# A new static order of block, tail, attention and readout steps in a two-group decoder trunk on eight cores

**Profiler page.** The page is one execution under the profiler, slowest core; times in us unless marked ns, Lnnn a source line. Parts: engine busy times, 40 slices in busy tenths (PEclk is TensorE's granted clock), DMA queues, the critical chain, the costliest instruction groups (busy, mean ns, idle before and its releaser), DMA issues.

```text
span 852.1 us, 34436 instructions; the slowest of 8 cores (842.7 to 852.1 us)
## 1 busy us (share of the span) xinstructions
PE 773.8 (91%) x15876; PEld 693.4 (81%) x15876; DVE 490.9 (58%) x813; ACT 428.8 (50%) x795; POOL 110.5 (13%) x217
## 2 busy tenths in 40 slices
PE   3979999998998999998998999797789999999995
PEld 2778888887887988887987898686579898989874
DVE  5465456465365466456567545835756565656666
ACT  4873463652373463662743731433555364545465
POOL 1070140140140140140130020121000000000000
PEclk9889999999698999999999999999999999999998
DMA  8640030030030030030012224004336757565752
GB/s 224 185 101 21 5 101 5 4 102 4 3 101 4 4 101 5 4 102 5 3 52 79 77 64 103 3 20 150 127 117 182 213 167 205 172 206 170 226 161 79
DMA packets 49564, 77.88 MB, mean 91 GB/s; under 512 B 4331, under 2 KB 35980, under 8 KB 49420
## 3 DMA queue, kind: packets, MB, share of 16 engines
q1 hardware_dynamic: 47376, 74.84, 29.6%
q10 hardware_dynamic: 2044, 0.84, 0.5%
HBM read 74.41 MB, written 1.64 MB: 89 GB/s over the span
## 4 chain that ended last, share of the span: by engine, by line
PE 74%; DVE 14%; ACT 5%; issue 5%; DMA 1%; SPq 0%; POOL 0%; ACTq 0%; DVEq 0%
PE pre_ps L495 8%; PE pre_ps L580 6%; PE pre_ps L496 6%; PE pre_ps L497 6%; PE pre_ps L1674 5%; PE pre_ps L1677 5%; PE pre_ps L1678 5%; PE pre_ps L1706 4%; PE pre_ps L1709 4%; PE pre_ps L1710 4%; DVE pre_up L1034 2%; DVE pre_xs L1070 2%; DVE pre_ax L1036 2%; PE pre_ps L642 2%; PE pre_ps L553 2%
## 5 line engine op out<-in xcount | busy, mean ns | idle before, releaser
L495 PE MATMUL pre_ps<-pre_h_hi,pre_w_hi 128*128 128x256 f32 x576 | 183.7, 319 | 10.3 <-DVE pre_vz L969 4.7
L497 PE MATMUL pre_ps<-pre_h_hi,pre_w_lo 128*128 128x256 f32 x576 | 166.3, 289 | 1.5 <-issue 1.5
L496 PE MATMUL pre_ps<-pre_h_lo,pre_w_hi 128*128 128x256 f32 x576 | 166.7, 289 | 0.8 <-issue 0.8
L495 PEld LDWEIGHTS pre_ps<-pre_h_hi,pre_w_hi 128*128 128x128 f32 x576 | 113.0, 196 | 20.9 <-DVE pre_vz L969 4.9
L496 PEld LDWEIGHTS pre_ps<-pre_h_lo,pre_w_hi 128*128 128x128 f32 x576 | 114.1, 198 | 2.3 <-issue 2.3
L497 PEld LDWEIGHTS pre_ps<-pre_h_hi,pre_w_lo 128*128 128x128 f32 x576 | 113.8, 198 | 0.9 <-issue 0.9
L2008 DVE TENSOR_TENSOR w_first<-raw,w_first 128x1024 fp32r<-128x1024 f32 x55 | 67.0, 1220 | 30.2 <-ACT w_first L1793 30.2
L1793 ACT ACTIVATE w_first<-raw 128x1024 fp32r<-128x1024 f32 x55 | 57.8, 1054 | 41.6 <-PE pre_ps L1674 38.5
L580 PE MATMUL pre_ps<-pre_xs,pre_ax 32*32 32x32 f32 x5120 | 57.7, 196 | 17.3 <-DVE pre_ax L1036 8.9
L580 PEld LDWEIGHTS pre_ps<-pre_xs,pre_ax 32*32 32x32 f32 x5120 | 51.1, 108 | 26.8 <-DVE pre_ax L1036 14.9
L750 ACT ACTIVATE pre_shifted<-pre_ps,par 128x256 f32<-128x256 f32 x72 | 33.9, 471 | 68.9 <-PE pre_ps L497 66.7
(11 more groups left out here) (310 smaller groups left out, 1820.7 us busy)
## 6 DMA issues: line engine op xcount, KB each, us to landing
raw<-in_w_ff_up SPq DMA_DIRECT2D x32, 512.0 KB, 3.8
raw<-in_w_ff_down SPq DMA_DIRECT2D x32, 512.0 KB, 4.5
pre_xt<-in_x_t SPq DMA_DIRECT2D x32, 256.0 KB, 3.7
pre_xt<-in_w_in SPq DMA_DIRECT2D x11, 512.0 KB, 4.2
raw<-in_w_out SPq DMA_DIRECT2D x8, 512.0 KB, 5.7
raw<-in_w_gate SPq DMA_DIRECT2D x8, 512.0 KB, 4.4
pre_kkr<-in_x SPq DMA_DIRECT2D x6, 512.0 KB, 3.9
pre_cum<-in_x SPq DMA_DIRECT2D x6, 512.0 KB, 4.8
```

The source lines that it names most:

```text
L495: T.matmul(dst, wh, hi[:, k, :], start=(k == 0), stop=False)
L496: T.matmul(dst, wh, lo[:, k, :], start=False, stop=False)
L497: mm = T.matmul(dst, wl, hi[:, k, :], start=False, stop=(k == DK - 1))
```

**Starting point.**

| what | before |
|---|---|
| time, median of 2 runs (lowest to highest) | 870.37 us (869.45 to 871.29) |
| time of the profiled execution | 854.21 us |
| its span, slowest core (all cores) | 852.1 us (842.7 to 852.1) |
| PE, DVE, ACT, POOL busy | 91%, 58%, 50%, 13% |
| share of the chain of waits on PE, DVE, ACT | 74%, 14%, 5% |
| mean granted clock of the cores | 0.964 to 0.977 |

**Computes.**

```python
h = rms_norm(x, norm_mix_g)
z = h @ w_in                                   # 1024 x 2560 columns
zs = token_shift(z[..., :RWKV_COLS], mu_shift) # z + (prev - z) * mu
r, k, v, xw, xa, xg = split(zs)
decay = exp(-exp(-softplus(-(w0 + tanh(xw) @ w_up)) - 0.5))
a = sigmoid(a0 + xa @ a_up); g = sigmoid(xg) @ g_up
kk = normalize(k * k_k); k = k * (1 + (a - 1) * k_a)
for t in tokens:                               # 8 heads of 64 x 64 state
    sa = state @ -kk_t
    state = state * w_t + sa (kk_t * a_t)^T + v_t k_t^T
    y = state @ r_t
rwkv_out = (group_norm(y) + bonus) * g
swa_out = sliding_window_attention(zq, zk, zv, sinks, rel_bias)   # window 128
x = x + concat(rwkv_out, swa_out) @ w_out
x = x + square(relu(rms_norm(x) @ w_ff_up)) @ w_ff_down
x = x + rms_norm(p @ ple_proj) * sigmoid(x @ ple_gate)
return rms_norm(x, final_norm_g)
```

**Modification.** The tables that fix the order get new positions: where lora0 to lora3, inv and norm stand among the pieces of the projection, at which step ScalarE, VectorE and GpSimd do each of their block steps, and where the steps of `TAIL` and `MIX` stand in the weaving. `weave`, the steps themselves, their waits and the buffers are as they were. A larger first number in `TAIL` and `MIX` puts a step later; steps with one number stand next to each other.

```diff
--- before.py
+++ after.py
@@ -178,8 +178,8 @@
 
 
 PIECES = 6
-BEHIND = {1: ["lora0"], 2: ["lora1"], 3: ["lora2"], 4: ["lora3"], 5: ["inv", "norm"]}
-PRE_STEPS = [step for i in range(len(PRE_F)) for step in [(f"z{i}", r) for r in range(PIECES)] + [(job, 0) for job in BEHIND.get(i, [])]] + [("end", 0)]
+BEHIND = [((3, 0), "lora0"), ((3, 0), "lora1"), ((4, 1), "lora2"), ((4, 5), "lora3"), ((5, 3), "inv"), ((5, 5), "norm")]
+PRE_STEPS = [step for i in range(len(PRE_F)) for r in range(PIECES) for step in [(f"z{i}", r)] + [(job, 0) for at, job in BEHIND if at == (i, r)]] + [("end", 0)]
 K_OF_PIECE = np.array_split(range(DK), PIECES)
 LOWS = 4
 
@@ -189,15 +189,16 @@
 
 
 PRE_PE = [job for job, r in PRE_STEPS if r == (PIECES - 1 if job[0] == "z" else 0) and job not in ("inv", "end")]
-BLOCK_ACT = [((1, 0), "mu0"), ((1, 1), "tanh"), ((1, 2), "lz_hi"), ((2, 0), "mu1"), ((2, 1), "sw0"), ((2, 2), "av0"), ((2, 4), "kk_sq0"),
-             ((3, 0), "mu2"), ((3, 1), "sw1"), ((3, 2), "av1"), ((3, 3), "kk_sq1"), ((4, 0), "mu3"), ((4, 1), "sw2"), ((4, 2), "av2"), ((4, 3), "kk_sq2"),
-             ((5, 0), "mu4"), ((5, 1), "sw3"), ((5, 2), "av3"), ((5, 3), "kk_sq3"), ((6, 0), "mu5"), ((6, 0), "ends"), ((6, 0), "p_exc"), ((6, 1), "p_inv"),
-             ((6, 2), "ak"), ((6, 3), "high0"), ((6, 4), "ascale"), ((6, 5), "high1"), ((7, 0), "mu6"), ((7, 2), "high2"), ((7, 4), "high3"),
-             ((8, 0), "mu7"), ((8, 2), "sum0"), ((8, 3), "sum1"), ((8, 6), "mu8")]
-BLOCK_DVE = [((1, 1), "zs0"), ((1, 3), "lz_lo"), ((2, 1), "zs1"), ((3, 1), "zs2"), ((4, 1), "zs3"), ((4, 3), "guess"), ((5, 1), "zs4"), ((5, 3), "cum"),
-             ((6, 1), "zs5"), ((6, 1), "q"), ((6, 2), "alpha"), ((6, 3), "scale0"), ((6, 3), "scale1"), ((6, 3), "kp"), ((6, 4), "scale2"), ((6, 4), "scale3"), ((6, 5), "beta"),
-             ((7, 0), "scale4"), ((7, 1), "zs6"), ((7, 1), "scale5"), ((7, 2), "scale6"), ((7, 3), "scale7"), ((8, 1), "zs7"), ((8, 6), "zs8"), ((8, 6), "edge")]
-BLOCK_POOL = [((4, 1), "mean"), ((4, 5), "rinv"), ((6, 4), "low0"), ((7, 0), "low1"), ((7, 2), "low2"), ((7, 4), "kappa"), ((7, 5), "low3")]
+BLOCK_ACT = [((0, 1), "mu0"), ((1, 0), "tanh"), ((1, 3), "lz_hi"), ((1, 3), "mu1"), ((2, 4), "sw0"), ((2, 4), "av0"), ((2, 5), "kk_sq0"),
+             ((3, 2), "mu2"), ((3, 2), "sw1"), ((3, 5), "av1"), ((3, 5), "kk_sq1"), ((3, 5), "mu3"), ((4, 0), "sw2"), ((4, 0), "av2"),
+             ((4, 3), "kk_sq2"), ((4, 3), "mu4"), ((4, 5), "sw3"), ((4, 5), "av3"), ((4, 5), "kk_sq3"), ((5, 2), "mu5"), ((5, 4), "ends"),
+             ((6, 0), "p_exc"), ((6, 2), "p_inv"), ((6, 4), "ak"), ((6, 5), "high0"), ((7, 0), "ascale"), ((7, 0), "high1"), ((7, 5), "mu6"),
+             ((8, 1), "high2"), ((8, 2), "high3"), ((8, 2), "mu7"), ((8, 6), "sum0"), ((8, 6), "sum1"), ((8, 6), "mu8")]
+BLOCK_DVE = [((0, 4), "zs0"), ((1, 5), "lz_lo"), ((2, 0), "zs1"), ((3, 1), "zs2"), ((4, 0), "zs3"), ((4, 1), "guess"), ((4, 5), "zs4"),
+             ((4, 5), "cum"), ((6, 0), "zs5"), ((7, 0), "q"), ((7, 0), "alpha"), ((7, 0), "scale0"), ((7, 0), "scale1"), ((7, 0), "kp"),
+             ((7, 0), "scale2"), ((7, 0), "scale3"), ((7, 0), "beta"), ((7, 0), "scale4"), ((7, 1), "zs6"), ((7, 5), "scale5"), ((7, 5), "scale6"),
+             ((8, 0), "scale7"), ((8, 1), "zs7"), ((8, 5), "zs8"), ((8, 5), "edge")]
+BLOCK_POOL = [((0, 5), "mean"), ((2, 4), "rinv"), ((7, 3), "low0"), ((7, 5), "low1"), ((8, 2), "low2"), ((8, 2), "kappa"), ((8, 4), "low3")]
 place = lambda at: len(PRE_STEPS) - 1 if at == (8, 6) else PRE_STEPS.index((f"z{at[0]}", at[1]))
 here = lambda table, s: [step for at, step in table if place(at) == s]
 marked = lambda table, *others: [step for _, step in table if not step.startswith(others)]
@@ -216,12 +217,12 @@
 TOK_DVE = upto("xn", DK)
 TOK_LOW = upto("lo", LOWS)
 
-TAIL = [(0.000, "front0"), (0.015, "evac0"), (0.041, "score0"), (0.054, "mask0"), (0.083, "front1"), (0.097, "evac1"), (0.102, "score1"),
-       (0.141, "mask1"), (0.194, "mm0"), (0.212, "prep1"), (0.244, "mm1"), (0.252, "prep2"), (0.288, "mm2"), (0.306, "prep3"), (0.343, "mm3"),
-       (0.370, "prep4"), (0.406, "mm4"), (0.424, "inv"), (0.460, "q"), (0.478, "q_copy"), (0.514, "x21"), (0.529, "x21_copy"), (0.538, "bp0"),
-       (0.553, "bprime0"), (0.587, "turn0"), (0.616, "kp0"), (0.645, "gain0"), (0.646, "bprime1"), (0.665, "bp1"), (0.679, "grow00"),
-       (0.693, "state00"), (0.729, "grow01"), (0.743, "state01"), (0.765, "turn1"), (0.792, "kp1"), (0.845, "gain1"), (0.865, "grow10"),
-       (0.885, "state10"), (0.915, "grow11"), (0.925, "state11")]
+TAIL = [(0.0000, "front0"), (0.0000, "evac0"), (0.0000, "score0"), (0.0000, "mask0"), (0.0377, "front1"), (0.0377, "evac1"), (0.0542, "score1"),
+        (0.0542, "mask1"), (0.1039, "mm0"), (0.1414, "prep1"), (0.1414, "mm1"), (0.1414, "prep2"), (0.2253, "mm2"), (0.2253, "prep3"),
+        (0.3233, "mm3"), (0.3233, "prep4"), (0.4183, "mm4"), (0.4225, "inv"), (0.4806, "q"), (0.4847, "q_copy"), (0.5351, "x21"),
+        (0.5351, "x21_copy"), (0.5700, "bp0"), (0.5742, "bprime0"), (0.6051, "turn0"), (0.6051, "kp0"), (0.6714, "gain0"), (0.6714, "bprime1"),
+        (0.6798, "bp1"), (0.6798, "grow00"), (0.6798, "state00"), (0.6923, "grow01"), (0.7965, "state01"), (0.8246, "turn1"), (0.8246, "kp1"),
+        (0.8911, "gain1"), (0.8911, "grow10"), (0.9103, "state10"), (0.9854, "grow11"), (0.9854, "state11")]
 TAIL_AT = [at for at, _ in TAIL]
 TAIL_PE = (["alpha0", "beta0", "v0", "score0", "alpha1", "beta1", "v1", "score1", *upto("mz", LEVELS), "q", "x21", "bprime0", "kappa0", "turn0", "kprime0", "gain0", "bprime1",
             "kappa1", "grow00", "grow01", "turn1", "kprime1", "gain1", "grow10", "grow11"])
@@ -1216,17 +1217,17 @@
 
 
 Z_SPAN = 0.72
-MIX = [(0.100, "loads"), (0.150, "store_v"), (0.298, "vt0"), (0.345, "vt1"), (0.275, "sc00"), (0.285, "lg00"), (0.300, "ex00"), (0.310, "sc10"),
-       (0.335, "dn00"), (0.340, "lg10"), (0.355, "pt00"), (0.360, "ex10"), (0.380, "dn10"), (0.395, "pt10"), (0.425, "sc01"), (0.435, "lg01"),
-       (0.445, "sc11"), (0.450, "ex01"), (0.450, "dn01"), (0.460, "lg11"), (0.475, "pt01"), (0.480, "ex11"), (0.500, "dn11"), (0.515, "pt11"),
...
-       (0.817, "high1"), (0.817, "yk0"), (0.820, "low1"), (0.826, "yk1"), (0.835, "ya0"), (0.840, "ym0"), (0.844, "yq0"), (0.849, "yv0"),
-       (0.853, "yr0"), (0.858, "yn0"), (0.871, "ya1"), (0.873, "ym1"), (0.875, "yq1"), (0.880, "out0"), (0.882, "rw0"), (0.884, "yv1"),
-       (0.885, "yr1"), (0.886, "wb0"), (0.887, "rh0"), (0.896, "yn1"), (0.898, "rl0"), (0.941, "out1"), (0.946, "rw1"), (0.950, "wb1"),
-       (0.955, "rh1"), (0.959, "rl1")]
+MIX = [(0.2275, "loads"), (0.2275, "store_v"), (0.2550, "sc00"), (0.2550, "lg00"), (0.2600, "vt0"), (0.2750, "ex00"), (0.3300, "sc10"),
+       (0.3350, "dn00"), (0.3350, "lg10"), (0.3350, "vt1"), (0.3575, "pt00"), (0.3575, "ex10"), (0.3725, "dn10"), (0.3925, "pt10"), (0.4125, "sc01"),
+       (0.4125, "lg01"), (0.4950, "sc11"), (0.4950, "ex01"), (0.4975, "dn01"), (0.4975, "lg11"), (0.5225, "pt01"), (0.5325, "ex11"), (0.5325, "dn11"),
...
+       (0.7710, "kc1"), (0.7710, "low0"), (0.7910, "high1"), (0.7910, "yk0"), (0.7910, "low1"), (0.7910, "yk1"), (0.7935, "ya0"), (0.8060, "ym0"),
+       (0.8235, "yq0"), (0.8260, "yv0"), (0.8260, "yr0"), (0.8710, "yn0"), (0.8710, "ya1"), (0.8710, "ym1"), (0.9255, "yq1"), (0.9255, "out0"),
+       (0.9255, "rw0"), (0.9255, "yv1"), (0.9255, "yr1"), (0.9255, "wb0"), (0.9255, "rh0"), (0.9255, "yn1"), (0.9355, "rl0"), (0.9405, "out1"),
+       (0.9405, "rw1"), (0.9980, "wb1"), (0.9980, "rh1"), (0.9980, "rl1")]
 MIX.sort(key=lambda place: place[0])
 FIN_HEAD = (0.920, 0.930, 0.940, 0.950)
 REST_TAIL = 0.890
```

**Forecast.** The prediction took the kernel as bound by TensorE, 91% busy. Its terms, 14 us of waits removed, 12 given back, 2 from the readout and 2 from the clock, summed to 6 us less: 864 us, range 850 to 875 us.

**After the run.** The edit saved 3.2% of the run time.

| what | before | after |
|---|---|---|
| time, median (runs) | 860.90 us (10) | 829.67 us (11) |
| ratio, 95% interval | | 0.9679 (0.9640 to 0.9719) |
| spans of the eight cores | 842.7 to 852.1 us | 817.6 to 827.5 us |
| mean granted clock of the cores | 0.964 to 0.977 | 0.978 to 0.988 |

The kernel is 3.2% faster by the ratio, which compares fast runs alone, while the medians are of all runs, and four of the ten before were slow executions (1.8% or more above the fastest).

The account below looks back on a forecast made before the run.

Parts of the forecast that it names:

- Only TensorE's idle time can move: Whole kernel: TensorE is 91% busy and every instruction stays, so the new order can change only its idle time.
- The clock gives back 2 us: Whole kernel: fewer pauses that let the clock fall were to save 2 us.
- 14 us of waits go, 12 us come back: Blocks and tails: about 14 us of TensorE waits removed, about 12 us given back as new waits in seven tails.
- the levels' 8.6 us: Levels of the inverse: 21 or more projection matmuls between later levels were to remove nearly all 8.6 us of waits.
- new waits at levels 0 and 1: Start of each tail: too few matmuls ahead, costing 0.6 us at level 0 and about 0.2 us at level 1.
- The wait of the second front: Blocks, behind VectorE's masks: two pieces instead of one ahead were to remove most of 3.9 us.
- The gains' waits: Blocks, behind ScalarE's copy: four pieces instead of two ahead of the first gain were to remove 2 of 2.8 us.
- The first scores: Blocks: following their front with no projection between, they were to wait about 1 us a block for eviction and handover.
- 2 us in attention and readout: Attention and readout: the earlier start of the readout was to save 2 us.
- The wait ahead of the last turn of the readout: Normalised readout: the largest wait there, 3.8 us, is a serial chain and was to stay.
- The strongest way to the other side: Tail starts: new stalls add up to 2.5 us a block and the readout wins nothing, giving 876 us.

**Why the prediction was wrong.**

**The main cause.** The new order made the kernel 3.2% faster (0.9679, 0.9640 to 0.9719), and most of it arises in the seven periods in which a block's projection is woven with the tail of the block before: 431.7 us became 412.3 us. With only the tables of block and tail new and the old readout order the kernel took 0.9774 of the time before, and the periods 409.8 us. The 19 us have three parts, measured on all eight cores:

- TensorE's occupied time, counted at full clock, fell from 396.3 to 387.7 us (8.6 us), as a stretch of projection matmuls is cut by a small group 111 times instead of 154.
- Its idle time fell from 28.1 to 23.3 us (4.8 us): the second front and the gains no longer wait, and the five levels of the triangular inverse wait 7.0 in place of 9.0 us.
- The time at the low clock fell from 17.1 to 3.4 us, worth an estimated 3.8 to 5.0 us by the pace of the matmuls at the two clocks (0.21 against 0.12 us from start to start in the projection, 1.93 against 1.29 us for a level). With half of that time taken as lost it is 5.7 us, and the three parts add up to 19.1 us; with less, the occupied time fell by so much more.

Idle time and the low clock hang together on how far apart the levels stand: with level 2 moved to 9 matmuls behind level 1 (21 after the change) and level 4 to 6 behind lora1 (18), and nothing else, the periods took 428.7 us, with 33.0 us idle and 13.7 us at the low clock. The parts don't simply add up: with 28 cuts put back into the new order, occupied time rose by 6.2 us, but idle and low-clock time fell, and the periods took only 1.8 us more. How much the new steps of ScalarE, VectorE and GpSimd gave, apart from those of TensorE, was not tried.

**"Only TensorE's idle time can move" was the step that failed.** The forecast argued from 91% busy and from unchanged instructions. But busy time depends on the order. On the slowest core it fell from 773.8 to 753.6 us, in part because less of it ran at the low clock (49.8 us before, 22.0 us after), and in part because there are fewer handovers. In the trace before, projection matmuls start 0.12 us apart, and one visit of a small group between them reads as follows (TensorE, start and length in us):

```profile
369.81 0.28 PE L496 MATMUL pre_ps<-pre_h_lo,pre_w_hi 128*128 128x256 f32 x1
369.93 0.28 PE L497 MATMUL pre_ps<-pre_h_hi,pre_w_lo 128*128 128x256 f32 x1
370.14 0.68 PE L642 MATMUL pre_ps<-state,pre_raw 64*64 64x64 f32 x16
370.75 0.38 PE L495 MATMUL pre_ps<-pre_h_hi,pre_w_hi 128*128 128x256 f32 x1
370.97 0.28 PE L496 MATMUL pre_ps<-pre_h_lo,pre_w_hi 128*128 128x256 f32 x1
```

The group starts 0.21 us behind the last projection matmul, not 0.12, and the second projection matmul behind it follows the first by 0.22 us. No idle time is listed, since the array's pipeline still counts as busy. Counted over the periods, 43 cuts fewer gave 8.6 us (0.20 us each). Put back into the new order, 28 cuts cost 6.2 us (0.22 each); taken out of the old one, 28 gave 3.4 us (0.12 each). So the cost of a cut is 0.1 to 0.2 us here, and the forecast had no term for it. The Trainium skill, page "TensorEngine Tiling (Array Packing)", section Key Properties, says that changing the tiling mode drains TensorE. The trace agrees: the groups of two transposes use 128x128 tiles like the projection, and they start 0.12 us behind it, with no cost of entry.

```profile
361.75 0.28 PE L497 MATMUL pre_ps<-pre_h_hi,pre_w_lo 128*128 128x256 f32 x1
361.86 0.39 PE L606 MATMUL pre_ps<-pre_eye 128*128 128x256 f32 x2
```

So it is in the median of 108 such entries in the periods before, while groups with 32x32, 64x32, 64x64 or 64x128 tiles start 0.21 to 0.24 us behind the projection (medians by group, all cores at full clock). Behind a group the second projection matmul follows the first by 0.20 us even where the tiles are 128x128, so that part is not the change of mode alone.

**"The clock gives back 2 us" was mis-sized.** It gave 3.8 to 5.0 us in the periods, by the estimate above. Before, all eight cores had a low stretch near 268 us, and five one near 210 us; of these stretches the new order left one, on one core. At each of them lies a stall of TensorE of 1.2 to 2.2 us for which the trace shows no semaphore, among levels that wait for VectorE. Four cores had one near 477 us too, by a stall ahead of the matmuls of the norm. The stalls without a semaphore did not become less in sum (11.0 us before, 11.5 us after, median of the cores), so it is not they alone. That the spacing of the levels matters is shown by the kernel with two levels moved close: each wait was at most 1.0 us, and low-clock time rose from 3.4 to 13.7 us. The Trainium skill, "TensorE: Matmul & The Clock Gate", section What's actually happening, says that activity releases the throttle and that the gate has two states; the records here show 1.2 and 2.4 GHz only, and low stretches behind pauses.

**"14 us of waits go, 12 us come back" had the right mechanism, with slips in the reading.** The forecast took nearly all of the levels' 8.6 us as gone, and 0.6 and 0.2 us a tail as new waits at levels 0 and 1; the trace after shows 6.3 us of level waits, 0.74 and 0.28 us in one tail, and none at the later levels. It had 21 or more matmuls between the later levels; the trace has 21, 18 and 18, the last two with a lora group beside them, and that was enough. The wait of the second front (3.9 us) went as forecast. The gains' waits went too, but they stood ahead of the second gain and not the first, and not by more cover: 12 matmuls in place of 21 now stand between it and the group before. ScalarE's copy for it began 3.0 us behind the start of that group before, right after another step of 2.07 us, and 0.7 us behind it after (six of the seven tails). The first scores were given 1 us a tail; the trace lists 3.0 us in all. Semaphore waits of TensorE in the periods fell from 15.9 to 11.0 us, 4.9 us where the sum had 2 us.

**"2 us in attention and readout" was too little.** The stage fell from 104.8 to 100.1 us, and its semaphore waits from 9.4 to 4.3 us. The wait ahead of the last turn of the readout, 3.8 us before and thought to stay, was 2.5 us after. Against the old readout order on the same blocks the gain is 5.8 us in this stage, of which 1.5 us go again in the feed-forward part.

**The strongest way to the other side** (new stalls of 2.5 us at each tail's start) did not arise: in one tail, the first scores and levels 0 and 1 waited 0.57, 0.74 and 0.28 us, together 1.6 us, and no such wait in the periods is over 0.8 us.

**The starting point.** The forecast took 6 us off 870.37 us, the median of two runs. The median of all ten runs before is 860.90 us, so 9.5 us of the distance between 864 and 829.67 us were in the start and not in any step. The two profiled executions took 854.21 and 829.6 us, 24.6 us apart, and their spans show 24.4 us of it (median core, 850.6 to 826.2 us).

**What to carry to other kernels.**

When a dense stream and small groups share TensorE, count how often the order switches between them, next to the waits: a switch cost 0.1 to 0.2 us here and shows as busy time. It is no loss where it fills a wait: with 28 switches more the new order took 1.8 us more in its periods, and no more over its whole profiled span. Give every producer-consumer pair of a serial chain its full latency in dense work (here 2.3 us, about 19 matmuls), because a wait can cost more than its length: the two levels moved close waited 12.3 us more for VectorE, and the periods grew by 16.4 us, with 10.3 us more at the low clock. Move the whole chain: spreading the levels alone, with their neighbours left squeezed, made the periods 20.4 us longer.

**What the runs showed of the hardware.**

**Stalls without a semaphore follow the supply of instructions.** The bursts of 128 small matmuls of a level, and the projection matmuls right behind them, were cut by stalls of up to 2.2 us with no semaphore behind them, at much the same places of the program on most cores (near 209 and 267 us before). They summed to 8 to 12 us in the periods of most kernels here, and to 12.5 us with the levels spread, where lora0's waits for VectorE (10.6 us) are listed with them. The page before has the queue that brings instructions, and core 2 one of the stalls:

```profile
q8 instruction: 125, 2.05, 1.0%
210.63 0.37 PE L495 MATMUL pre_ps<-pre_h_hi,pre_w_hi 128*128 128x256 f32 x1 [1.91 <-issue]
```

A packet of that queue (16 KB) ended at 209.35 us on this core, and TensorE went on 1.28 us later. It is so for all of them: of the 90 stalls over 0.3 us in the periods before, on eight cores, each ends 1.22 to 1.61 us behind the end of such a packet, and of the 98 after, 1.23 to 1.56 us; TensorE's waits for a semaphore end 0.0 to 6.9 us behind one in the kernel before. The 125 packets stand beside 31,752 matmuls and weight loads, 254 to a packet, and a level alone has 256. In the periods packets started 3.2 us apart or more, and a level took 1.29 us. So the stalls look like those of a stream that outruns its instructions. That is argued from times that agree on every core; no run changed the supply. An estimate from these numbers: the five levels of a tail hold five packets of instructions, and five packets take about 16 us to come at 3.2 us each.

**The clock.** The granted clock fell behind or in pauses of 1 to 2 us each: on core 2 of the kernel before, TensorE was busy 7.04 us between 200 and 210 us, and the mean granted clock of the next 10 us was 0.67.
